# Four 32x32 diagonal blocks as one 128x128 weight block in the inverse of a chunked RWKV-7 stage

## What was changed

The two tiles `pw` become four times as wide: [128, 8, 128] in place of [128, 8, 32]. GpSimd clears them once, and VectorE writes each 32-row group of the transposed power into its own 32 columns, so that each of the 8 weight blocks is a 128x128 block with four 32x32 blocks on its diagonal and zeros elsewhere. That takes four transposes of 32 partitions where one of 128 partitions was. `square` then makes one product of 128x128 weights where it made four of 32x32: 8 products in place of 32, and 16 records in place of 64. The moving data, 64 columns (32 in the first and last `square`), and the place of the result stay.

```diff
-        pw = [s.sb(f"pw{i}", [P, BLK, C]) for i in range(2)]
+        pw = [s.sb(f"pw{i}", [P, BLK, P]) for i in range(2)]
...
+            for w in pw:
+                pool.memset(w[:, :, :], 0.0).then_inc(cleared, 1)
...
-                pe.wait_ge(p_ok, 5 * m + r + 1)
+                pe.wait_ge(p_ok, 20 * m + 4 * r + 4)
...
                 for b in range(BLK):
-                    for p in range(4):
-                        w = rows(p)
-                        if r == 0:
-                            src, at = low[w, b, :], slice(64 * b, 64 * b + C)
-                        elif r < 4:
-                            src, at = ta[r % 2][w, b, :, :].rearrange("p i c -> p (i c)"), slice(64 * b, 64 * b + 64)
-                        else:
-                            src, at = ta[r % 2][w, b, 1, :], slice(64 * b + C, 64 * b + 64)
-                        last = pe.matmul(zz[w, 0, at], pw[r % 2][w, b, :], src, start=True, stop=True)
+                    if r == 0:
+                        src, at = low[:, b, :], slice(64 * b, 64 * b + C)
+                    elif r < 4:
+                        src, at = ta[r % 2][:, b, :, :].rearrange("p i c -> p (i c)"), slice(64 * b, 64 * b + 64)
+                    else:
+                        src, at = ta[r % 2][:, b, 1, :], slice(64 * b + C, 64 * b + 64)
+                    last = pe.matmul(zz[:, 0, at], pw[r % 2][:, b, :], src, start=True, stop=True)
...
-                dve.transpose(pw[0][:, :, :], lower(gram[m % 2])).then_inc(p_ok, 1)
+                if m == 0:
+                    dve.wait_ge(cleared, 2)
+                for p in range(4):
+                    dve.transpose(pw[0][rows(p), :, rows(p)], lower(gram[m % 2])[rows(p), :, :]).then_inc(p_ok, 1)
...
-                    dve.transpose(pw[(r + 1) % 2][:, :, :], ta[(r + 1) % 2][:, :, 0, :]).then_inc(p_ok, 1)
+                    for p in range(4):
+                        dve.transpose(pw[(r + 1) % 2][rows(p), :, rows(p)], ta[(r + 1) % 2][rows(p), :, 0, :]).then_inc(p_ok, 1)
```

More of the change, by code:

```diff
@@ L1035, in stage_rwkv @@
                                "gth_ok", "gate_ok", "y_out_ok", "stored"))
+        cleared = s.sem("cleared")
         s_turned, s_copied, wrote = s.sem("s_turned"), s.sem("s_copied"), s.sem("wrote")
```

## The computation

```python
def rwkv7_scan(r, decay, k, v, kk, kka, s0):
    def step(s, inp):
        r_t, w_t, k_t, v_t, kk_t, kka_t = inp
        s_kk = jnp.einsum('bhvk,bhk->bhv', s, kk_t)
        s = s * w_t[:, :, None, :] - s_kk[..., None] * kka_t[:, :, None, :] + v_t[..., None] * k_t[:, :, None, :]
        return s, jnp.einsum('bhvk,bhk->bhv', s, r_t)
    xs = tuple(jnp.swapaxes(t, 0, 1) for t in (r, decay, k, v, kk, kka))
    s_final, ys = lax.scan(step, s0, xs)
    return jnp.swapaxes(ys, 0, 1), s_final
```

## Where the time went without the edit

| | |
|---|---|
| median of 3 runs | 4122.83 us (4117.01 to 4134.82) |
| profiled execution: time, span | 4129.95 us, 4128.4 us |
| first to last product of `square` in the trace | 2360.5 to 3005.5 us |
| 2480 to 2620 us: TensorE, VectorE, ScalarE, GpSimd busy | 105.29, 72.62, 73.96, 45.08 of 140 us |
| 2340 to 3030 us and one stretch of 40 us twice, 730 us in sum: TensorE busy | 548.72 us |
| granted TensorE clock, 2480 to 2620 us | 0.76 of full |
| granted clock in stretches of 4 us, 2698 to 2742 us | 0.61, 1.00, 1.00, 1.00, 0.60, 0.50, 0.62, 1.00, 0.73, 0.50, 0.50 |
| 32x32 products of one `square`: 64 records, at 2710.10 us and 2718.55 us | 1.09 us and 1.08 us |
| products of `key_sums` at 2719.55 us: 8 records, 128x128 weights, 2 columns | 1.87 us |

### Its profile

The page is one execution under the profiler, slowest core; times in us unless marked ns, Lnnn a source line. Parts: engine busy times, 40 slices in busy tenths (PEclk is TensorE's granted clock), DMA queues, the critical chain, the costliest instruction groups (busy, mean ns, idle before and its releaser), DMA issues. The chain is left out here.

```text
span 4128.4 us, 78297 instructions
## 1 busy us (share of the span) xinstructions
PE 3531.5 (86%) x31389; PEld 2068.2 (50%) x31389; DVE 2128.6 (52%) x4094; ACT 1134.4 (27%) x2370; POOL 523.8 (13%) x665
## 2 busy tenths in 40 slices
PE   8999999999999979999588577777740798999988
PEld 4444455555555545555477466665630343444444
DVE  2048899999999857666222345455427111111211
ACT  4236600000000034444112345445420121111111
POOL 3320000000000000000230132333316000000000
PEclk9999999999999979999767667667755899999997
DMA  4331111111111121000451111111050302020100
GB/s 143 79 89 48 38 57 54 57 59 53 58 59 53 49 71 32 19 20 8 128 160 41 31 36 36 38 32 41 19 165 13 107 26 81 28 79 29 48 34 9
DMA packets 208613, 229.70 MB, mean 56 GB/s; under 512 B 26201, under 2 KB 184340, under 8 KB 207796
## 3 DMA queue, kind: packets, MB, share of 16 engines
q1 hardware_dynamic: 150488, 119.10, 10.2%
q0 software_dynamic: 21952, 57.08, 4.7%
q10 hardware_dynamic: 35868, 49.13, 3.4%
HBM read 156.65 MB, written 68.59 MB: 55 GB/s over the span
## 5 line engine op out<-in xcount | busy, mean ns | idle before, releaser
L409 PE MATMUL fro_acc<-h_t,fro_w 128*128 128x416 f32 x3280 | 1175.6, 516 | 0.0
L409 PEld LDWEIGHTS fro_acc<-h_t,fro_w 128*128 128x128 f32 x3280 | 615.1, 190 | 543.5 <-issue 536.5
L692 DVE TENSOR_SCALAR_CACHE_REDUCE fro_work<-scores,fro_real 128x384 uint8<-128x384 f32 (+6 forms) x462 | 656.2, 1474 | 2.1
L516 ACT ACTIVATE fro_out<-fro_acc 128x416 f32<-128x416 f32 (+3 forms) x230 | 118.0, 513 | 793.3 <-PE fro_acc L409 711.5
L1981 PE MATMUL mrg_po<-wo,mrg_mrg 128*128 128x512 f32 (+1 forms) x544 | 239.0, 599 | 9.5 <-DVE mrg_mrg L2072 9.5
L2729 DVE CUSTOM_DVE_ANT_0 att_seen<-att_ps,scores 128x512 f32<-128x512 f32 (+3 forms) x320 | 182.7, 609 | 119.0 <-PE att_ps L2618 118.3
L2008 PE MATMUL mrg_pg<-wg,mrg_x_t 128*128 128x512 f32 (+1 forms) x544 | 236.2, 592 | 0.0
L2088 DVE SCALAR_TENSOR_TENSOR mrg_th<-mrg_th,mrg_pw 128x1024 f32<-128x1024 f32 (+1 forms) x17 | 20.8, 1221 | 405.8 <-ACT mrg_th L2049 405.8
L658 DVE SCALAR_TENSOR_TENSOR scores<-fro_work,w_idx,scores 128x512 f32<-128x512 f32 (+3 forms) x280 | 188.0, 671 | 40.0 <-ACT fro_work L573 13.1
L2654 PE MATMUL att_po<-att_prob_t,att_v 128*64 128x128 f32 x2176 | 184.1, 288 | 2.3 <-DVE att_prob_t L2770 1.2
L2631 PE MATMUL att_pt<-ident,att_seen 128*128 128x128 f32 x1088 | 183.4, 290 | 1.5 <-ACT att_seen L2699 1.5
(11 more groups left out here) (428 smaller groups left out, 4914.2 us busy)
## 6 DMA issues: line engine op xcount, KB each, us to landing
z_t<-fro_out ACTq DMA_DIRECT2D x180, 208.0 KB
fro_w<-in_w_in SPq DMA_DIRECT2D x41, 512.0 KB, 4.1
sat_kv<-in_cache_kv POOLq DMA_DIRECT2D x128, 128.0 KB, 2.6
sat_kv<-in_cache_kv SPq DMA_DIRECT2D x128, 128.0 KB, 2.5
mrg_m_in<-z_t POOLq DMA_DIRECT2D x32, 512.0 KB, 4.1
rwk_zi<-z_t SPq DMA_DIRECT2D x16, 838.5 KB, 5.6
z_t<-fro_out ACTq DMA_DIRECT2D x45, 192.0 KB
scores<-in_x_prompt SPq DMA_DIRECT2D x16, 512.0 KB, 8.6
```

Of the source, the lines that this page charges most:

```text
L409: last = pe.matmul(acc[e % 2][:, 0:CW], w[block_no % 3][:, kk, :], h_t[:, kk, CW * g:CW * g + CW], start=(kk == 0), stop=(kk == KD - 1))
L516: act.activation(out[e % 3][0:width, 0:m], acc[e % 2][0:width, 0:m], ACT.Copy).then_inc(evicted, 1)
L692: chain.mark(dve.tensor_scalar(junk[b % 2][:, 0:n], scores[:, c:c + n], realf[:, b:b + 1], None, op, ALU.add, accum_out=count[:, b:b + 1]))
```

## Measured

Slower: a run takes 3.1% more time than it did.

The kernel with the change took 4254.92 us (median of 4 runs, 4236.0 to 4266.26) against 4127.68 us before (4 runs): a ratio of 1.0306, 95% interval 1.026 to 1.0351, 127 us slower. The forecast was 4160 us (4095 to 4215).

The account below looks back on a forecast made before the run. The prediction took TensorE to set the pace of the recurrent stage. Its terms, +120 - 66 - 10 + 10 = +54 us, less 15 us for a better clock, led to 4160 us, range 4095 to 4215 us.

Parts of the forecast that it names:

- TensorE sets the pace of the stage: Recurrent stage: TensorE busy about three quarters of it, so the products of `square`, 110 us busy, lie on the path.
- A full record at 0.18 us, 230 us for the squares: Squares on TensorE: 16 records of 128x128 weights, 2.9 us a square, 230 us in all, 120 us more than now.
- Issue idle of 66 + 10 us is saved: TensorE's issue idle: all 65.7 us ahead of the squares saved, and some 10 us at other lines.
- A better clock takes 15 us off: TensorE clock: full products gain and denser work may hold the higher level longer, 15 us off.
- VectorE's transposes show with 10 us: Four transposes for one of 436 ns: most meets VectorE's idle time, 0.6 us x 16 = 10 us shows.
- The range, 4095 to 4215 us: Whole kernel: range around the predicted 4160 us; slower by over 0.5% was given chance 0.57.
- the way to end faster: Squares with the clock near full: 1.9 us each, 150 us in all, issue idle gone, kernel at 4090 us.

## Afterwards

### Why the prediction was wrong

The prediction had the right sign and too small a size: 4160 us, +37 on the median then known, against +127. Its sum was +120 for TensorE in the squares, -66 and -10 for issue idle, +10 for VectorE and -15 for the clock.

The main cause: a square (the 8 products of one `square`, 16 matmul records) with full 128x128 float32 weights takes TensorE 2.0 us at 2.4 GHz and 3.6 to 3.7 us at 1.2 GHz, where the 64 small records took 1.1 us at either level, and with the change the recurrent stage runs at the lower level most of the time (granted clock 0.57 of 2.4 GHz, before 0.70). In the profiled executions the squares went from 110.4 to 274.1 us of TensorE, the stage's other products, which the change doesn't touch, from 416 to 471 us, and only 78 us came back from idle time: +163.7 + 54.8 - 78.2 = +140 us, which is the stage's growth (722.1 to 862.4 us).

Point by point:

- **TensorE sets the pace of the stage.** Right in the main: its busy time grew by 218 us and the stage by 140, and the other stages moved by 7 us down and 3 us up. It isn't the whole: with the four transposes alone, and the small products kept, TensorE was busy 534 us in place of 526 and the kernel still took 26 us more.
- **A full record at 0.18 us, 230 us for the squares.** Mis-sized: 0.214 us and 274 us. The rate was taken from records at the kernel before's mix of levels. At the upper level alone 80 squares would be about 80 x 2.0 = 160 us, at the lower alone 80 x 3.65 = 292; an estimate that mixes the two by the stage's clock gives about 239 us at the 0.70 of before and 274 at 0.57, so much of what is over 230 came with the level. The estimate is rough: at 0.62, in another execution of the same kernel, it gives 260 us, and the squares took 238. The Trainium skill, "TensorE: Matmul & The Clock Gate", section "LDWEIGHTS (loading the stationary operand)", says that a load's time goes by the weight columns and not by the rows. The trace of the kernel before agrees: loads of 32 columns lasted 102 to 174 ns (median 107) with 64 rows and 101 to 173 ns (median 108) with 32 rows, and the shortest load of 128 columns lasted 182 ns with 64 rows and 186 ns with 128. With blocks of 64x64, twice as many records took 123.5 us in place of 274, and the kernel 4137.48 us against 4117.19 before on that chip; there width, place in the array and clock changed together.
- **Issue idle of 66 + 10 us is saved.** The total came out, but by luck: two errors cancelled. The 65.7 us ahead of the squares add up the gaps of the matmul records (30.8 us) and of the weight loads (35.0 us), mostly the same gaps, so that only about 31 us could be won there. At the stage's other lines far more than 10 us was won: the matmul records of the whole stage lost 86.8 us to issue before and 8.0 us after. TensorE's idle time in the stage fell from 196 to 117 us.
- **A better clock takes 15 us off.** This is the step that failed, and with the wrong sign. The argument was that denser work may hold the upper level longer. TensorE was indeed busy for more of the stage, 86% against 73% (in part because the same products last longer at the lower level), and the clock fell from 0.70 to 0.57; between 2702 and 2730 us it was busy in nearly every instant, at 0.50. The Trainium skill, "TensorE: Matmul & The Clock Gate", section "What's actually happening", says that the clock follows how busy the engine has been and that activity releases the throttle. In busy time this stretch doesn't bear that out. That the clock carries a large part of the loss is shown in two ways. Two executions of the same changed kernel at different levels (0.57 and 0.62 in the stage) took 4266.3 and 4224.3 us. And moving 128 columns in place of 64 in the three middle squares, which adds work and takes none away, raised the clock to 0.72 and brought the kernel from 114 us over the one before (4242.01 against 4127.97 us) to 49 us over (4166.44 against 4117.19 on another chip). These 49 us stay although the clock over the whole execution is then that of the kernel before (0.882 to 0.886 against 0.881 to 0.886). With one transpose in place of four, the same widening raised the clock from 0.64 to 0.76 and turned 56 us over into 22 us under.
- **VectorE's transposes show with 10 us.** Too low. Beside the small products they cost 26 us alone (4143.05 against 4117.19). Beside the full products they cost more: from the products alone (56 us over) to the whole change (114 us over) is 58 us, and with wider moving data from 22 us under to 49 us over, 71 us. Waits are only a part of it. With wider moving data TensorE's idle time in the stage goes from 133 to 165 us, 29 us of that in waits of matmul records for VectorE, and its busy time from 573 to 611 us at a clock of 0.72 for 0.76. With narrow moving data the share depends on the execution: from 660 us busy and 113 idle with one transpose to 745 and 117 in one execution with four, and to 685 and 136 in the other, at 0.64, 0.57 and 0.62. So the transposes cost both through waits and through the level, and the runs don't fix the shares. Each of the four takes 433 ns, as the one for all partitions did, so VectorE spends 138.7 us in place of 34.9; my theory that this falls wholly in idle time fell too.
- **The range, 4095 to 4215 us.** Its upper end had no room for a clock that gets worse. It named the upper level for all squares (4090 us) as the way to end faster and had nothing of the kind on the other side, though full blocks at the lower level were already visible, 8 records in 1.87 us. At that rate 80 squares of 16 records are 299 us, and the same sum without the gain of 15 us gives about 4246 us, an estimate above the range.

What stays open: why the wider moving data keeps the higher level, and why the four transposes lower it beside full products; the runs show the level, not what sets it. The two runs with one transpose compute another recurrence with many zeros in the results, so that a part of their better clock could come from the data; no run here tests that. The pair with four transposes, narrow and wide, computes the same results and shows the same direction. The stage figures are each of one profiled execution; over all executions the mean clock of the span was 0.849 to 0.862 for the change (8) and 0.882 to 0.886 with wider moving data (4), and the two ranges don't overlap. The kernels compared across the two chips were each set against the kernel before on their own chip.

### What to carry to other kernels

Before trading many small products for few full ones, price the full ones at both levels of the clock, as rows of the same kernel show them, and forecast with the worse one too; the small products here took the same time at either level and so hid the low clock. A change that makes TensorE denser can leave it at the lower level, and then the neighbours pay as well: look at the granted clock of the stage and at the per-record time of lines that weren't touched. Before counting idle time as a gain, see whether the figure lists matmul records and weight loads for the same gap. An operation of VectorE that is split by partitions can cost its full time for each part, as the transposes did here (433 ns for each of four, 436 ns for one).

### What the runs showed of the hardware that I had not expected

- TensorE stayed at a granted clock of 0.50 from 2702 to 2734 us while busy for 31.9 of 32 us, with full and small weight blocks and 32 to 128 moving columns. Twice the moving columns in nearly all products of 48 of 80 squares raised the clock of the stage by 0.10 to 0.15 and made the kernel 65 to 78 us faster, each set against the kernel before on its chip.
- The same program ran 42 us apart in two executions (4224.3 and 4266.3 us) with the stage's clock at 0.62 and 0.57.
- A transpose on VectorE of 32 partitions x 256 elements took 433 ns, one of 128 x 256 took 436 ns.
- Issue idle of the matmul records ahead of the squares was 30.8 us with 5120 small records, 4.4 us with 2560 of 64x64 weights, and none that the view lists with 1280 of 128x128.
